# Copies in memory paced over attention, gains in two later transfers, first attention units on one set of banks, last block gated later

**Profile.** One profiled execution on the slowest core, in us unless ns is written; L12 is line 12 of the kernel. 1 busy time (PEld: TensorE's weight loads), 2 busy tenths in 40 slices (PEclk: granted clock), 3 DMA queues, 4 the chain that ended last, 5 costly groups with the idle time before them and its releaser, 6 DMA issues.

```text
span 2181.4 us, 46038 instructions; the slowest of 8 cores (2168.9 to 2181.4 us)
## 1 busy us (share of the span) xinstructions
PE 2055.9 (94%) x15354; PEld 1148.6 (53%) x15354; DVE 804.4 (37%) x2368; ACT 1327.1 (61%) x2518; POOL 594.2 (27%) x942
## 2 busy tenths in 40 slices
PE   6699999999999988989999999999999999989999
PEld 2354545454444456656666665445454545456644
DVE  3473737476556500000000012255353535522221
ACT  4352626267777688989999981045363646689700
POOL 3252433346777630000000001033232324600000
PEclk9899999999999999999999999999999999999999
DMA  9857575979888499993000017961414153230176
GB/s 144 146 118 141 109 152 103 197 137 168 159 157 158 119 188 144 114 110 49 2 1 2 2 26 180 250 167 40 119 40 119 57 141 115 81 117 2 35 173 141
DMA packets 65481, 241.11 MB, mean 111 GB/s; under 512 B 8184, under 2 KB 20352, under 8 KB 60160
## 3 DMA queue, kind: packets, MB, share of 16 engines
q0 software_dynamic: 27568, 127.97, 35.8%
q1 hardware_dynamic: 37680, 110.19, 18.3%
HBM read 297.37 MB, written 66.06 MB: 167 GB/s over the span
## 4 chain that ended last, share of the span: by engine, by line
PE 50%; ACT 22%; issue 13%; POOL 7%; DVE 5%; DMA 3%; DVEq 0%; ACTq 0%; POOLq 0%; SPq 0%
PE ps L764 29%; ACT PT L987 19%; PE ps L878 10%; PE ps L836 3%; POOL ST L1305 3%; PE ps L851 3%; POOL T L1329 2%; DMA GB<-gains 1%; DVE KH L1082 1%; DMA xTp<-xloc_p 1%; PE ps L817 1%; PE ps L781 1%; ACT JK L911 1%; PE ps L802 1%; PE ps L864 1%
## 5 line engine op out<-in xcount | busy, mean ns | idle before, releaser
L764 PE MATMUL ps<-W,xTp 128*128 128x512 bf16 x2832 | 644.7, 381 | 20.2 <-DVE W L1041 19.3
L987 ACT ACTIVATE PT<-ps,negc 128x1536 bf16<-128x1536 f32 x448 | 633.6, 1543 | 37.8 <-PE ps L836 34.7
L911 ACT ACTIVATE JK<-ps 128x128 bf16<-128x128 f32 x594 | 159.2, 274 | 460.0 <-PE ps L764 454.5
L764 PEld LDWEIGHTS ps<-W,xTp 128*128 128x128 bf16 x2832 | 268.4, 98 | 320.4 <-issue 30.3
L764 PE MATMUL ps<-W,xTs 128*128 128x512 bf16 x1920 | 431.7, 379 | 1.2 <-DVE ysb L1206 1.2
L1305 POOL TENSOR_TENSOR ST<-ST,mhalf 128x2 f32<-128x2 f32 x297 | 209.7, 706 | 452.7 <-DVE ST L1067 451.3
L851 PEld LDWEIGHTS ps<-VAEp,PT 128*128 128x128 bf16 x4096 | 263.4, 98 | 108.5 <-issue 31.0
L851 PE MATMUL ps<-VAEp,PT 128*128 128x129 bf16 x4096 | 295.0, 221 | 17.9 <-issue 15.4
L836 PE MATMUL ps<-QAp,KATp 128*128 128x512 bf16 x1024 | 283.2, 384 | 8.6 <-issue 4.2
L764 PEld LDWEIGHTS ps<-W,xTs 128*128 128x128 bf16 x1920 | 182.4, 98 | 200.2 <-issue 1.7
L1182 DVE COPY OC<-ps 128x258 f32<-128x258 f32 x64 | 24.4, 421 | 589.6 <-PE ps L851 589.6
(11 more groups left out here) (119 smaller groups left out, 2196.2 us busy)
## 6 DMA issues: line engine op xcount, KB each, us to landing
xTp<-xseq_p POOLq DMA_DIRECT2D x65, 512.0 KB, 6.6
W<-wl POOLq DMA_DIRECT2D x52, 512.0 KB, 15.4
wbf<-W SPq DMA_DIRECT2D x12, 2048.0 KB, 8.9
W<-wbf SPq DMA_DIRECT2D x12, 2048.0 KB, 10.0
ores<-xres SPq DMA_DIRECT2D x64, 256.0 KB, 6.5
y<-ysb SPq DMA_DIRECT2D x64, 256.0 KB, 5.3
xTs<-xbf POOLq DMA_DIRECT2D x26, 512.0 KB, 5.5
RK<-ropek SPq DMA_DIRECT2D x81, 128.0 KB, 3.3
```

Of the source, the lines that this page charges most:

```text
L764: m = PE.matmul(ps[:, it["bank"], :], lhsT=XT[it["tag"]][:, it["slot"], c, :], rhs=w[:, c, :], start=(c == 0), stop=(c == 15))
L911: ACTE.activation(out=JK[n % 2 * 2 + h][:], in_=ps[:, it["bank"], h * 128:(h + 1) * 128], func=ACT.Square, accum_out=ST[n % 4][:, h:h + 1] ...
L987: ACTE.activation(out=PT[v % 3][:, 0:n], in_=ps[:, b:b + 3, :].rearrange("p a n -> p (a n)")[:, 0:n], func=ACT.Exp, bias=negc[:, 0:1]).the ...
```

**Old kernel.**

- median of 3 runs: 2183.93 us
- the profiled execution's own time: 2182.47 us
- its span (slowest core; all cores 2168.9 to 2181.4): 2181.4 us
- PE busy: 2055.9 us (94%)
- ACT busy: 1327.1 us (61%)
- DVE busy: 804.4 us (37%)
- POOL busy: 594.2 us (27%)
- q0, software queue: 127.97 MB, 35.8% of 16 engines
- q1, hardware queue: 110.19 MB, 18.3%

**Task.**

```python
def encoder_layer(h, norm_w, w_in, q_norm_a, k_norm_a, q_norm_b, k_norm_b, rpb, w_out, rope_tabs):
    B, N, _ = h.shape
    u = rms_norm(h, norm_w) @ w_in.astype(h.dtype)
    qa, ka, va, za, qb, kb, vb, zb = jnp.split(u, split_points(), axis=-1)
    qa = apply_axial_rope(rms_norm(qa.reshape(B, N, N_HEADS_A, HEAD_DIM), q_norm_a), rope_tabs)
    ka = apply_axial_rope(rms_norm(ka.reshape(B, N, N_KV_A, HEAD_DIM), k_norm_a), rope_tabs)
    va = va.reshape(B, N, N_KV_A, HEAD_DIM)
    ya = global_gqa(qa, ka, va) * jax.nn.silu(za)
    qb = rms_norm(qb.reshape(B, N, N_HEADS_B, HEAD_DIM), q_norm_b)
    kb = rms_norm(kb.reshape(B, N, N_HEADS_B, HEAD_DIM), k_norm_b)
    vb = vb.reshape(B, N, N_HEADS_B, HEAD_DIM)
    yb = neighbourhood_attention(qb, kb, vb, rpb) * jax.nn.silu(zb)
    y = jnp.concatenate([ya, yb], axis=-1) @ w_out.astype(h.dtype)
    return h + y
# y_prompt = encode(x_prompt), y_sample = encode(x_sample), each with 16 meta tokens ahead
```

**Change tried.** The copies in memory lose the 16 that hold the sample's whole sequence (these tiles are now loaded in f32 with a cast), and the other 22 pieces (12 quarters by partition of three weight blocks, 10 token tiles) are issued one after every 14th attention unit. The gains come in two transfers in tick 7 instead of six ahead of the list, and the constants made from them in tick 12. Weight blocks from the third on are fetched one quarter per tick instead of all four in one tick. The batch norms of the stream go to the end of a tick, and the rope sum goes ahead of the next group's KH in the kva block. The first two attention units both use banks 5 to 7 and stand inside the end of the projections, with the first V products after them. The last attention block's `fin` stands after the first transposes of the output stage, and only transposes 4 to 7 wait for it.

```diff
--- before.py
+++ after.py
@@ -232,7 +232,7 @@
-            if k in vat:
+            if k in vat and k <= n1 + 1:
                 out.append(("ves", vat[k]))
@@ -255,13 +255,16 @@
                 out.append(("v", G(k - 1)))
+            if G(k - 1) and G(k - 1)["kind"] == "kva" and G(k - 2) and "r" in G(k - 2):
+                out.append(("add", G(k - 2)))
+            if G(k - 1):
                 out.append(("kh", G(k - 1)))
...
                 out.append(("be", it))
-            if G(k - 2) and "r" in G(k - 2):
+            if G(k - 2) and "r" in G(k - 2) and not (G(k - 1) and G(k - 1)["kind"] == "kva"):
                 out.append(("add", G(k - 2)))
@@ -279,9 +282,16 @@
                 out.append(("sqx", x))
-            if k == 6 and si == 0:
+            if k in vat and k > n1 + 1:
+                out.append(("ves", vat[k]))
+                out.append(("powxs", vat[k]))
+            if k == 2 and si == 0:
+                out.append(("consts0", {}))
+            if k == 7 and si == 0:
+                out.append(("gains", {"x": local[seq[8]]}))
+            if k == 12 and si == 0:
                 out.append(("consts", {}))
-            if k == 12 and si == 0:
+            if k == 14 and si == 0:
                 out.append(("consts2", {}))
@@ -293,6 +303,8 @@
                     out.append(("wfetch", bl))
+                if i >= 2 and 0 <= k - tick_of[i - 2][1] - 1 < 4:
+                    out.append(("wquarter", (bl, k - tick_of[i - 2][1] - 1)))
                 if i >= 1 and bl["scaled"]:
@@ -303,7 +315,7 @@
             for hd in heads[2:]:
-                if k == [kk for kk, l in nbat.items() if heads[heads.index(hd) - 2]["items"][-1] in l][0] + 2:
+                if k == [kk for kk, l in nbat.items() if heads[heads.index(hd) - 2]["items"][-1] in l][0] + 2 + hd["hh"] % 2:
                     out.append(("btload", hd))
@@ -326,7 +338,7 @@
                 for u, tiles in enumerate(units):
-                    v = dict(v=state["v"], tag=tag, si=si, h=h, b=b, tiles=tiles, first=u == 0, last=u == len(units) - 1, blk=blk)
+                    v = dict(v=state["v"], u=len(vs), tag=tag, si=si, h=h, b=b, tiles=tiles, first=u == 0, last=u == len(units) - 1, blk=blk)
                     state["v"] += 1
@@ -336,8 +348,13 @@
         order.append(("sc", vs[0]))
+        order.extend(tail[0])
         order.append(("ex", vs[0]))
-        for out in tail:
+        order.append(("sc", vs[1]))
+        order.extend(tail[1])
+        order.append(("ex", vs[1]))
+        order.append(("pv", vs[0]))
+        for out in tail[2:]:
             order.extend(out)
@@ -345,16 +362,16 @@
                 order.append(("wkeep", outb[n]))
-            order.append(("cast", {}))
-        order.append(("sc", vs[1]))
-        order.append(("ex", vs[1]))
         for q, v in enumerate(vs):
...
                 order.append(("ex", vs[q + 2]))
-            order.append(("pv", v))
-            if v["last"]:
+            if q > 0:
+                order.append(("pv", v))
+            if v["last"] and q + 1 < len(vs):
                 order.append(("fin", v["blk"]))
+            if tag == "p" and q % 14 == 4 and q < 14 * 22:
+                order.append(("cast", {"c": q // 14, "after": v}))
@@ -368,6 +385,7 @@
             order.append(("oe", a))
+        order.append(("fin", vs[-1]["blk"]))
         for q, o in enumerate(oys):
@@ -426,7 +444,7 @@
     normw_d = dram("normw_t", [128, 16])
-    gains = dram("gains", [6, 128])
+    gains = dram("gains", [1, 6 * 128])
     gcols = dram("gcols", [128, 2])
@@ -435,7 +453,7 @@
     wbf = dram("wbf", [17, 128, 16 * 512], kind="Internal", dt=BF16)
-    xbf = dram("xbf", [26, 128, 2048], kind="Internal", dt=BF16)
+    xbf = dram("xbf", [10, 128, 2048], kind="Internal", dt=BF16)
@@ -591,7 +609,10 @@
         def att_banks(v):
-            return 5 if v["v"] % 2 == 0 else 2
+            return 5 if v["u"] % 2 or v["u"] == 0 else 2
+
+        def om_bank(it):
+            return (it["o"] + 2) % 4
@@ -602,6 +623,7 @@
         d_const = sem("d_const")
+        d_rpb = sem("d_rpb")
         d_rm1 = sem("d_rm1")
@@ -819,17 +841,19 @@
                 elif st == "sc":
-                    v, si, tag = it["v"], it["si"], it["tag"]
-                    if v - (NV[0] if si else 0) == 0:
+                    v, u, si, tag = it["v"], it["u"], it["si"], it["tag"]
+                    if u == 0:
                         wait(s_be, NB[si])
                         wait(s_tev, NG[si] - 3)
-                    if v - (NV[0] if si else 0) == 1:
+                    if u == 1:
+                        wait(s_ex, v)
+                    if u == 2:
                         wait(s_tev, NG[si])
...
                         wait(*v_done(groups[NG[si] - 1]))
-                    if v - (NV[0] if si else 0) >= 2:
+                    if u >= 2:
                         wait(s_ex, v - 1)
@@ -848,15 +872,17 @@
                         for qt in range(4):
-                            m = PE.matmul(acc_a(qt), lhsT=PT[v % 3][:, a * 512 + qt * 128:a * 512 + (qt + 1) * 128], rhs=ve,
+                            m = PE.matmul(acc_a(qt), lhsT=PT[it["u"] % 3][:, a * 512 + qt * 128:a * 512 + (qt + 1) * 128], rhs=ve,
                                           start=(it["first"] and a == 0 and qt % 2 == 0), stop=(it["last"] and t == NT[tag]),
...
                     if it["j"] == 0:
+                        wait(s_fin, 16 * (it["si"] + 1) - 1)
+                        wait(s_ex, NV[it["si"]])
+                    if it["j"] == 4:
                         wait(s_fin, 16 * (it["si"] + 1))
-                        wait(s_ex, NV[it["si"]])
                     if q >= 4:
@@ -873,9 +899,11 @@
                         wait(s_oy, o - 3)
+                    if o % 32 == 2:
+                        wait(s_fc, 32 * (si + 1))
                     w = wbuf(blk)
                     for c in range(16):
-                        m = PE.matmul(ps[:, o % 4, :], lhsT=OTT[:, c, it["j"] * 128:(it["j"] + 1) * 128], rhs=w[:, c, :],
+                        m = PE.matmul(ps[:, om_bank(it), :], lhsT=OTT[:, c, it["j"] * 128:(it["j"] + 1) * 128], rhs=w[:, c, :],
                                       start=(c == 0), stop=(c == 15))
@@ -962,6 +990,7 @@
                     if kind == "qzb":
+                        wait(s_c, 3)
                         ACTE.activation(out=dst, in_=turned(it), func=ACT.Copy, scale=gqk[:, 0:1]).then_inc(s_tev, 1)
@@ -975,16 +1004,16 @@
                     wait(s_sc, v + 1)
-                    if v in (0, NV[0]):
+                    if it["u"] == 0:
                         wait(s_ssx, NX[si])
-                    if v in (2, NV[0] + 2):
+                    if it["u"] == 2:
                         wait(s_t2, NRG[si] + NT[it["tag"]] + (it["tag"] == "p"))
                         wait(s_t1, NT1[si + 1])
-                    if v >= 3:
+                    if it["u"] >= 3:
                         wait(s_pv, v - 2)
...
                     b = att_banks(it)
-                    ACTE.activation(out=PT[v % 3][:, 0:n], in_=ps[:, b:b + 3, :].rearrange("p a n -> p (a n)")[:, 0:n], func=ACT.Exp,
+                    ACTE.activation(out=PT[it["u"] % 3][:, 0:n], in_=ps[:, b:b + 3, :].rearrange("p a n -> p (a n)")[:, 0:n], func=ACT.Exp,
                                     bias=negc[:, 0:1]).then_inc(s_ex, 1)
@@ -1009,9 +1038,11 @@
             for st, it in order:
-                if st == "consts":
-                    wait(d_const, 16 * 8)
+                if st == "consts0":
+                    wait(d_rpb, 16)
                     DVE.tensor_reduce(out=gmx[0:8, 7:8], in_=rpbt[0:8, :], axis=AX.X, op=ALU.max).then_inc(s_c, 1)
+                elif st == "consts":
+                    wait(d_const, 16 * 3)
                     DVE.tensor_reduce(out=gmx[:, 0:4], in_=GT[:], axis=AX.X, op=ALU.max, apply_absolute_value=True)
@@ -1200,10 +1231,11 @@
                     wait(s_om, o + 1)
+                    wait(s_fin, 16 * (it["si"] + 1))
                     wait(d_res[o % 5], 16 * (o // 5 + 1))
...
                         wait(d_y[r], 16 * k)
-                    DVE.tensor_tensor(out=ysb[r][:], in0=ps[:, o % 4, :], in1=ores[o % 5][:], op=ALU.add).then_inc(s_oy, 1)
+                    DVE.tensor_tensor(out=ysb[r][:], in0=ps[:, om_bank(it), :], in1=ores[o % 5][:], op=ALU.add).then_inc(s_oy, 1)
@@ -1220,13 +1252,13 @@
                         if kind_of_load == "loc":
-                            POOL.wait_ge(d_cast, 16 * 29)
+                            POOL.wait_ge(d_cast, 16 * 22)
                             POOL.wait_ge(s_om, x_pace(it))
                     a = it["src"][1]
-                    if si:
-                        src = xbf[a if kind_of_load == "loc" else 10 + a, :, :]
+                    if kind_of_load == "loc":
+                        src = (xbf if si else xloc["p"])[a, :, :]
                     else:
-                        src = (xloc if kind_of_load == "loc" else xseq)["p"][a, :, :]
```

(38 more changed lines are left out.)

**Forecast.** It took attention as bounded by ScalarE's exponentials, the stages before mostly by TensorE, the start by loads. Terms -16 -9 -8 -5.6 -3 +2, about -40 us, took 2183.9 to 2144 us, range 2128 to 2163.

**Outcome.** Run time went down by 2.6%.

The kernel after takes 2130.32 us, the median of four runs; before it was 2184.16 us, also of four. One of the four (2353.77 us) had its cores at a lower clock, as some executions of any of these kernels have, and such runs are left out of the ratios and of what follows. The ratio is 0.9744, interval [0.9727, 0.9761]: 54 us less. The profiled execution has a span of 2127.4 us (2123.5 to 2127.4 over the cores), where before it was 2181.4 us.

What follows compares the result with a forecast made beforehand.

Steps and rivals of the forecast that it cites:

- the copies in memory: Start of prompt attention: dropping 16 copies and spreading the other 22 pieces ends late instruction fetches that stall TensorE, -16 us.
- The cut to two thirds: Prompt attention, 790 to 1010 us: only about two thirds of ScalarE's 23.9 us of waits for scores come back, -16 us.
- The start: Kernel start: later, larger gain transfers remove TensorE's 16.1 us tree-add wait, but the second weight block lands late, -9 us.
- The stream: Stream: moving batch norms behind the tick and the rope sum ahead of KH returns a third and more, -8 us.
- The later finish of the last block: Ends of both attention stages: the later fin gate takes away both TensorE waits of 2.8 us, -5.6 us.
- Two first units on one set of banks: The two stage ends before attention: two units on one set of banks fill them, -3 us.
- Weight quarters one per tick: Weight blocks: quarters sent up to three ticks later could cost time, as could piecewise copies hitting a fetch, +2 us together.
- The rival in which late quarters stall TensorE in most blocks: Most of eleven weight blocks: quarters land after scaling slots, stalling TensorE 3 to 5 us each, 2200 us; slower: chance 0.02.

**Why the prediction was right, and where its terms were off.**

The prediction was 2144 us, range 2128 to 2163, faster: 2130.3 us lies inside, near the lower end. It summed to -40 us, and the kernel gained 54 us. One of its steps failed, one had the wrong sign, and three were too small.

**Main cause: the copies in memory, forecast -16 us, measured -22.7 us.** The prediction read TensorE's stalls in prompt attention as late instruction fetches behind 29 copies issued together, and counted on two thirds of ScalarE's 23.9 us of waits. With the copies' part put alone into the kernel before, that kernel took 2159.6 us, prompt attention shrank from 532.7 to 510.0 us, and ScalarE's waits fell to 2.7 us. With the kernel after left as it is but for its 22 pieces issued one behind the other, the time rose from 2130.3 to 2145 us and TensorE had stalls of up to 4.7 us again. So spreading them helps; that there are also fewer of them shortens a burst, and what that alone is worth was not run. The cut to two thirds was the mistake: of ScalarE's 23.9 us of waits 21.2 us went, nearly all of what prompt attention gained. In all kernels with spread pieces a core has at most two stalls of more than 0.8 us left, at 797 to 833 us, where other transfers still fill the DMA engines; the longest was 4.6 us. That each stall is a late block of instructions rests on two things that the traces show. In the kernel before, the stalls end 0.7 to 1.5 us behind a 16,384-byte packet of the instruction queue, all 53 on the eight cores. And on the six cores of each kernel whose traces lack no records, all 104 stalls, 41 of them in the kernel before, stand at whole multiples of 256 TensorE instructions from each other.

**The start, forecast -9 us, measured -8.6 us.** TensorE stood 16.1 us behind a vector engine that waited for the gains. The prediction kept about half of it, since the second weight block lands late, and that is what happened: the wait for the tree add went, the waits for scaled weights rose from 19.3 to 26.2 us. With the gains sent as before, the kernel after took 2137 us. The 8.6 us are those of the slowest cores; the median core started 6.3 us earlier.

**The stream, forecast -8 us, measured -0.4 us in the prompt and -0.5 us over the sample's projections.** This step failed. The prediction took a third and more of TensorE's waits for the rope sum outside the stage ends, about 21 of 31.0 us, as time to be had. (The two stage ends held 12.3 us of these waits; the 9.5 us that it set aside are the longest one in each.) Those waits did end (0.9 us left), but moving the batch norms behind the tick made TensorE wait 19.9 us for them ahead of its next norm matmuls. With only the norms put back into the middle of the tick and the sum left ahead, the two streams became 3.5 us shorter (the total 3 us, 2127 us) and 11.9 us of waits for the rope sum returned. Both kernels have 17 waits of the one kind or the other. With the norms in the middle of the tick, GpSimd makes the batch's power of 1.04 us ahead of the head norms' power, and the rope sum is late; with the norms behind the tick, they are late themselves. So the move mostly changed the name of the wait. Why the sum's new place gave 2.4 us in each stream and not more stays open.

**The later finish of the last block, forecast -5.6 us, measured -5.1 and -5.2 us in the two stages, 10.3 us in all.** The mechanism was right, the size was half. Only the wait of 2.8 us was counted in each, not what it does to TensorE's clock: behind it the granted clock stood at half (1.2 GHz) for 6.8 us in the kernel before. With the wait put back into the kernel after, eight transposes took 1.01 us instead of 0.61 us. In that run the time rose by about 8 us, and the two stages by 9.3 us.

**Two first units on one set of banks, forecast -3 us, about -5.3 us and -3.0 us by difference.** Prompt attention fell by 28.0 us, of which the copies alone gave 22.7 us; sample attention has no copies and fell by 3.0 us. Two exponentials and the first V products now stand inside the end of the stream: from the first exponential to the third it took 10.8 us before and 6.2 us after in the prompt. This part was not run alone.

**Weight quarters one per tick, forecast +2 us, measured -3 to -4 us.** The sign was wrong. (The 2 us stood at once for late quarters and for spread pieces of the copies that still hit a fetch.) Four issues of a weight block in one tick held GpSimd for 2.2 us ahead of its power, and so TensorE for 1.5 us in each of three ticks; one per tick has no such wait. These 4.6 us were part of the 31.0 us of waits for the rope sum. With the four issued together again the stretch from the first rotated q head to the first streamed key took 377.0 instead of 372.8 us, and those three waits returned. The rival in which late quarters stall TensorE in most blocks did not occur: outside the first two blocks no wait for scaled weights shows.

Sum of the stages: -8.6 -3.2 -0.4 -28.0 -5.1 -0.5 -3.0 -5.2 = -54.0 us. That the total was within the range is partly luck: a term that failed (8 us forecast, 1 us measured) stood against four that were too small. Had the stream given its 8 us as well, the time would have been about 2123 us, below the range.

**What to carry to other kernels.**

A background transfer that nobody waits for can still stop an engine if it fills the DMA queues for long, so give it a pace tied to the work (one piece per so many units) before cutting its bytes. Price an idle gap of TensorE with the clock that it loses behind it, read from the granted clock, not with the wait alone. Before counting a wait as gain, ask which engine's chain sets the tick: moving one step of it may only rename the wait. To tell a stall for instructions from others, count the engine's instructions between the stalls.

**What the runs showed of the hardware.**

- With 95.6% of the 16 DMA engines' time in the software queue, TensorE stood up to 4.47 us (5.6 us on another core) with no engine to wait for, at places 24 to 28 us and exactly 512 of its instructions apart, each stall ended by a 16,384-byte packet of the instruction queue. With one 512 KB piece per 20 us, six kernels had at most two stalls of more than 0.8 us per core, the longest 4.6 us.
- A gap of 2.8 us in TensorE's work at a stage end was followed by 6.8 us at the half clock, and cost 4 to 5 us in all. A gap of 2.3 us, the same on all eight cores of the kernel after at the start of prompt attention, was followed by 6.8 us at the half clock on five of them, by 3.4 us on one, and by none on two, the slowest core among them.
- Four DMA issues by GpSimd in one tick, each about 0.6 us on its own timeline, delayed TensorE by 1.5 us through the power behind them.
